# A third buffer of rectified indexer scores in the sparse stage of a hybrid decoder step

## What was changed

Three buffers of 4 KB a partition hold rectified scores, and the wait of `relu_unit` follows the ring's size. The separate tile for the 8 sample rows of the mixer (`mix_sample`) is gone: its two halves are loaded by two transfers into rows 0 to 7 of `mix_in` and of `gdnT`, which the prompt's tiles use later, and the counts of `gdn_loaded` go up by one transfer.

```diff
+RELU_RING = 3
...
-        relu = [s.sb(f"relu{i}", [P, 1024]) for i in range(2)]
+        relu = [s.sb(f"relu{i}", [P, 1024]) for i in range(RELU_RING)]
...
-        mix_s = s.sb("mix_sample", [NB, D_MODEL])
+        mix_s = [mix[0:NB, :], gdnT[0:NB, :, :].rearrange("b r n -> b (r n)")]
...
-            sp.dma_start(mix_s[:, :], d["mix"][SEQ:SEQ + NB, :]).then_inc(S["gdn_loaded"], 16)
+            for c in range(2):
+                sp.dma_start(mix_s[c], d["mix"][SEQ:SEQ + NB, 512 * c:512 * c + 512]).then_inc(S["gdn_loaded"], 16)
...
-                            sp.wait_ge(S["gdn_loaded"], 16 * (b + 1))
+                            sp.wait_ge(S["gdn_loaded"], 16 * (b + 2))
...
-                pe.wait_ge(S["gdn_loaded"], 16 * (p + 2))
+                pe.wait_ge(S["gdn_loaded"], 16 * (p + 3))
...
-                        last = pe.transpose(ps[:, b * NB:(b + 1) * NB], mix_s[:, b * P:(b + 1) * P],
+                        last = pe.transpose(ps[:, b * NB:(b + 1) * NB], mix_s[b // 4][:, (b % 4) * P:(b % 4 + 1) * P],
...
-                if k >= 2:
-                    act.wait_ge(S["acc_done"], k - 1)
-                act.activation(relu[k % 2][:, 0:c1 - c0], ps_a[place["i", t, h, n] % 3][:, 0:c1 - c0],
+                if k >= RELU_RING:
+                    act.wait_ge(S["acc_done"], k - RELU_RING + 1)
+                act.activation(relu[k % RELU_RING][:, 0:c1 - c0], ps_a[place["i", t, h, n] % 3][:, 0:c1 - c0],
...
-                src = relu[k % 2][:, 0:c1 - c0]
+                src = relu[k % RELU_RING][:, 0:c1 - c0]
```

## The computation

```python
def _indexer_scores(qi, wi, ki):                       # 16 index heads of 64
    s = jnp.einsum('...thd,...sd->...ths', qi, ki) * (IDX_DIM ** -0.5)
    return jnp.einsum('...ths,...th->...ts', jax.nn.relu(s), wi) * (N_IDX_HEADS ** -0.5)
...
sc = jnp.where(kpos[None, :] <= qpos[:, None], sc, NEG_BIG)
_, sel = lax.top_k(sc, topk)                           # topk = 256
return _sparse_attend(qb, k1[sel], v1[sel], valid, bias)   # 8 heads of 64, softmax
...
mixed = jnp.concatenate([att, gdn], axis=-1)
hp = x + mixed @ w_out                                 # then the final RMSNorm
```

## The kernel as it stood

| | |
|---|---|
| time, median of 3 runs | 3498.87 us (3490.72 to 3502.37) |
| the profiled execution: time, span | 3491.74 us, 3490.0 us |
| mean granted TensorE clock | 0.906 |
| TensorE busy | 2812.3 us (81%) |
| VectorE busy | 1915.3 us (55%) |
| ScalarE busy | 1252.6 us (36%) |
| rectifying passes, `relu`, line 2199 | 352, 276.3 us, 2075.3 to 3213.0 us |
| weighing passes after the first head, `score`, line 2306 | 330, 331.1 us |

### Its profile

One profiled execution on the slowest core, in us unless ns is written; L12 is line 12 of the kernel. 1 busy time (PEld: TensorE's weight loads), 2 busy tenths in 40 slices (PEclk: granted clock), 3 DMA queues, 4 the chain that ended last, 5 costly groups with the idle time before them and its releaser, 6 DMA issues. The chain is left out here.

```text
span 3490.0 us, 40553 instructions
## 1 busy us (share of the span) xinstructions
PE 2812.3 (81%) x15273; PEld 1855.5 (53%) x15273; DVE 1915.3 (55%) x3303; ACT 1252.6 (36%) x2102; POOL 414.2 (12%) x518
## 2 busy tenths in 40 slices
PE   6997999999998994777777358787777777877778
PEld 3443445554445453777777344455555555555555
DVE  3330112235545305555555328889897888989842
ACT  0000001221110012222222005776768576786863
POOL 0001000000004101134323101110000000000000
PEclk9998999999998997999999657898988888998889
DMA  3104222321131211011110146654433332222223
GB/s 94 58 33 110 91 91 97 103 73 42 55 109 20 85 43 53 10 31 49 43 31 20 44 94 164 162 138 123 122 85 85 80 88 76 79 67 64 79 67 106
DMA packets 259777, 267.33 MB, mean 77 GB/s; under 512 B 41075, under 2 KB 200499, under 8 KB 252398
## 3 DMA queue, kind: packets, MB, share of 16 engines
q1 hardware_dynamic: 247206, 239.06, 24.5%
q0 software_dynamic: 3840, 18.94, 1.7%
q10 hardware_dynamic: 8544, 6.83, 0.6%
HBM read 200.79 MB, written 63.98 MB: 76 GB/s over the span
## 5 line engine op out<-in xcount | busy, mean ns | idle before, releaser
L781 PE MATMUL ps_f<-hT,w_blk 128*128 128x512 f32 x1792 | 816.0, 605 | 19.9 <-DMA w_blk<-in_w_in 19.9
L781 PEld LDWEIGHTS ps_f<-hT,w_blk 128*128 128x128 f32 x1792 | 330.5, 191 | 395.9 <-issue 371.4
L2088 PE MATMUL ps_a<-kidxT,qi_tile 128*128 128x512 f32 (+3 forms) x1216 | 347.5, 426 | 120.1 <-DVE row_max L2383 76.0
L2199 ACT ACTIVATE relu<-ps_a 128x1024 f32<-128x1024 f32 (+5 forms) x352 | 276.3, 812 | 398.7 <-PE ps_a L2088 269.0
L2088 PEld LDWEIGHTS ps_a<-kidxT,qi_tile 128*128 128x128 f32 x1216 | 246.6, 219 | 202.3 <-DVE row_max L2383 95.0
L2306 DVE SCALAR_TENSOR_TENSOR score<-relu,val,score 128x1024 f32<-128x1024 f32 (+5 forms) x330 | 331.1, 1033 | 41.6 <-ACT relu L2199 33.7
L2111 PE MATMUL ps_a<-ident,logit 128*128 128x128 f32 x1088 | 168.3, 300 | 123.2 <-ACT relu L2199 58.0
L2312 DVE TENSOR_SCALAR_CACHE_REDUCE hit_dve<-score,mids 128x384 bf16<-128x384 f32 (+6 forms) x182 | 255.2, 1402 | 0.3
L2102 PE MATMUL ps_a<-keyT,q_tile 128*128 128x512 f32 (+3 forms) x640 | 207.4, 454 | 59.3 <-ACT probT L2228 33.3
L2208 ACT ACTIVATE hit_act<-score,mids 128x512 bf16<-128x512 f32 (+6 forms) x182 | 247.1, 1358 | 18.5 <-DVE half_delta L2357 17.5
L2383 DVE CUSTOM_DVE_ANT_0 logit<-ps_a,mask_bias 128x1024 f32<-128x1024 f32 (+7 forms) x192 | 170.9, 910 | 143.1 <-PE ps_a L2102 136.9
(11 more groups left out here) (434 smaller groups left out, 4202.8 us busy)
## 6 DMA issues: line engine op xcount, KB each, us to landing
w_out_blk<-in_w_out SPq DMA_DIRECT2D x272, 128.0 KB, 2.8
w_out_blk<-in_w_out SPq DMA_DIRECT2D x136, 256.0 KB, 3.0
featT<-out_stage SPq DMA_DIRECT2D x28, 1024.0 KB
qi_tile<-featT SPq DMA_DIRECT2D x56, 256.0 KB, 4.6
qi_tile<-feat_low SPq DMA_DIRECT2D x56, 256.0 KB, 5.4
w_blk<-in_w_in SPq DMA_DIRECT2D x24, 512.0 KB
feat_low<-raw SPq DMA_DIRECT2D x12, 1024.0 KB, 8.4
qkv_in<-featT SPq DMA_DIRECT2D x16, 768.0 KB
```

Of the source, the lines that this page charges most:

```text
L781: last = pe.matmul(ps[:, n, :], w_blk[:, u, b, :], hT[:, b, cols(n)], start=(b == 0), stop=(b == KB - 1))
L2088: last = pe.matmul(ps[:, c - c0:e - c0], qi[:, part, h, :], keep["kidxT"][:, c:e], start=part == 0, stop=part == 1)
L2199: act.activation(relu[k % 2][:, 0:c1 - c0], ps_a[place["i", t, h, n] % 3][:, 0:c1 - c0], ACT.Relu).then_inc(S["relu_done"], 1)
```

## Expected

VectorE's 173 us of idle time from 2075 to 3213 us was the ceiling. Gains of 15, 10 and 3 us against about 1 us gave -27 us; with 3 us left to new waits, 3498.9 - 24 = 3475 us, range 3448 to 3498.

## Timing with the edit

About level: a run takes 0.31% less time than it did.

The changed kernel takes 3483.52 us (median of 13 runs, 3476.11 to 3493.74); the kernel before, run beside it, 3494.66 us (3484.79 to 3506.74). The ratio is 0.9969, with a 95% interval of 0.9960 to 0.9979: about 11 us faster, at the edge of the 0.3% that the prediction took as the line between a gain and none. The profiled execution's span fell from 3490.0 to 3477.6 us at a clock of 0.907 (0.906 before).

What follows compares the result with a forecast made beforehand.

Steps and rivals of the forecast that it cites:

- VectorE as the tightest engine: From 2075 to 3213 us VectorE is 85% busy, the tightest engine; its idle time, 173 us, is the most to win.
- ScalarE's wait falls by over half: ScalarE's wait for weighing passes to free a ring buffer, 81.5 us from 2500 to 3213 us, falls by over half.
- VectorE's own wait for rectified scores: VectorE's direct wait for rectified scores, 33.7 us over the whole index-score stage, should lose about 15 us.
- Earlier logits: From 2500 to 3213 us, VectorE's 45.7 us wait for logits behind TensorE's transposes loses about a quarter, 10 us.
- the early tiles: The stretch before 2500 us, with smaller tiles and mostly one unit a head, adds perhaps 3 us of gain.
- The wait for the final norm's row: The first weighing pass waits 22.6 us for this row; one more transfer ahead of it costs about 1 us.
- The strongest way to slower: Idle time merely moves and denser TensorE work lowers the clock by 0.02, giving 3509 us; chance of slower 0.07.

## Looking back

### Why the prediction named the right direction and twice the gain

**What the change did.** The stretch with index scores (1137.7 us) became 11.8 us shorter, and little else moved: it began at 2075.3 us before and 2073.8 after, and the part behind it took 277.0 us before and 277.9 us after. With the ring put back to two buffers and the rest of the change kept, the kernel took 1.0007 times the time before (0.9997 to 1.0017), so the third buffer is the cause. It shortens the run because ScalarE no longer holds so long the PSUM slots that TensorE's transposes need (TensorE's wait there fell from 58.0 to 20.4 us), so the projections and logits behind the transposes are done earlier, and VectorE, the engine with the most work, waits 12.2 us less for them (75.1 us for logits and 10.7 us for projections before, 71.4 and 2.2 us after). Most of that, 8.0 us, stood at five residual adds. Before, the transposes ahead of each had waited 1.9 to 3.5 us for a rectifying pass, and the projection behind them ran in part at the lower clock: 4.81 to 5.30 us for eight matmuls at a mean clock of 0.68 to 0.75. After, all five took 3.60 us at 1.00 and no add waited. With two buffers put back the five waits returned (the adds' whole wait was 10.5 us), with four they stayed away (2.2 us). How much of each belongs to the pause itself and how much to the clock behind it was not measured apart.

**VectorE as the tightest engine: right.** The prediction took its idle time, 173 us, as the ceiling; a gain of 11 us does not test that. Halving columns in VectorE's counting passes took 85.7 us of its work and 51.5 us of the stretch, 0.60 us of time for each us of work. For ScalarE's counting passes it was 0.31 (72.6 and 22.2 us), for TensorE's index matmuls 0.26 (88.5 us of busy time and 22.8 us). Each is one run; the stretch of two kernels with two buffers differed by 0.5 us (1137.7 and 1137.2). VectorE counts most, though none of the three counts fully: the three engines wait for each other in a fixed order, and what one gives up another takes back in part. The Trainium skill, page "TensorE: Matmul & The Clock Gate", section "Architectural detail: the array is 16× 32×32, not 1× 128×128", says that the instruction queues of ScalarE and VectorE are strictly first in, first out. The trace agrees: two weighing passes whose data lay ready at 2945.2 us stood behind VectorE's 3.36 us scan and started at 2951.78 us, when it was done.

**ScalarE's wait falls by over half: right.** It fell from 127.4 to 57.7 us. But little of it was on the path. Four buffers brought it to 19.9 us, and the time did not move measurably (0.9973 of the time before, against 0.9969). In the head with a wait of 7.95 us VectorE was busy throughout with counting and top-k marks, and took 22.02 us before and 22.03 us after. The waiting moved to TensorE, whose index matmuls stood 76.0, 99.7 and 126.4 us for VectorE's logits pass with two, three and four buffers.

**The term that failed: VectorE's own wait for rectified scores, 33.7 us, was to lose about 15 us.** It did not fall: 33.7 us before, 36.1 us with three buffers, 34.2 us with four. The prediction took it and ScalarE's wait for a buffer as two ends of one lack of buffers. But at any one moment they exclude each other: ScalarE waits for a buffer when VectorE is behind, VectorE waits for scores when the ring is empty. A deeper ring helps VectorE only where ScalarE can use it to get ahead, and here what held ScalarE ahead of these waits was something else. Before, at 16 of VectorE's 24 waits (24.2 us) the rectifying pass it waited for had itself just waited for TensorE's index matmuls; at 7 (8.6 us) ScalarE came to it straight from other work of its own, mostly counting passes; at one (0.9 us) a weighing pass had held it. One of the longest:

```profile
2893.62 1.73 ACT L2199 ACTIVATE relu<-ps_a 128x1024 f32<-128x1024 f32 x2 [1.38 <-PE ps_a L2088]
2894.68 2.22 DVE L2306 SCALAR_TENSOR_TENSOR score<-relu,val,score 128x1024 f32<-128x1024 f32 x2 [3.07 <-ACT relu L2199]
```

After, it is still there:

```profile
2884.39 1.73 ACT L2201 ACTIVATE relu<-ps_a 128x1024 f32<-128x1024 f32 x2 [1.51 <-PE ps_a L2090]
2885.45 2.21 DVE L2308 SCALAR_TENSOR_TENSOR score<-relu,val,score 128x1024 f32<-128x1024 f32 x2 [3.21 <-ACT relu L2201]
```

Less work for those two engines did shorten the wait: to 28.2 us with ScalarE's counting passes over half of their columns, to 21.6 us with half of the index matmuls.

**Earlier logits, 10 us of 45.7 us from 2500 us on, and 3 us from the early tiles: right in the sum, wrong in place.** The waits for TensorE lost 12.2 us together, but 8.5 us of it stood in the residual add, which reads the projection's result and which the prediction did not list. The logits pass lost only 3.7 us: from 2500 us on its wait went from 45.7 to 44.6 us, and ahead of that from 29.4 to 26.8 us. In VectorE's order the add comes just before the next logits, so a late TensorE may show up in either row. That the sum came out near 13 us is partly luck: the lower clock behind the transposes, which had a part in the adds' waits, was no part of the forecast.

**The smaller terms: right.** The wait for the final norm's row, behind one more transfer, went from 22.6 to 23.1 us. The strongest way to slower, that denser TensorE work lowers the granted clock, did not come: the clock was 0.86 over the stretch before and after. The runs point the other way: it rose behind the transposes, where pauses went away or got shorter, and fell to 0.81 with half of the index matmuls. Without the 15 us that failed, the prediction's sum would have been 9 to 12 us, and 11 were measured.

**The number.** 24 us were forecast and 11 measured. That the forecast time, 3475 us, came within 8.5 us is luck in part: it started from 3498.87 us, the median of three runs, and from the 3494.66 us of 13 runs the same 24 us would have been 12.9 us off.

### What to carry to other kernels

A producer's wait for a free buffer and the consumer's wait for data are not two measures of one lack: before giving a deeper ring credit for the second, look at what held the producer just ahead of it (here TensorE or its own passes at 23 of 24 waits). Then look for who else needs what the waiting producer holds (here the PSUM slots), and whether that chain comes back to the fullest engine at a moment when it is idle. Count a wait as gain only where the engine that sets the pace stands still in the timeline: 70 us of ScalarE's waiting gave 11 us here, and the next 38 us nothing that could be measured. When a wait vanishes and the time stays, look one engine upstream for the same microseconds.

### What the runs showed of the hardware

A short pause of TensorE could cost more than itself. Before, at five places where the transposes had waited 1.9 to 3.5 us, the mean granted clock over the eight matmuls behind them was 0.68 to 0.75, in part at the lower of the two levels (1.2 GHz), and they took 4.81 to 5.30 us; after, the same eight took 3.60 us at 1.00 (2.4 GHz) at all five. At three of the five the transposes' wait was gone, at two 1.6 and 1.8 us of it were left. It did not come of every pause: at five other places before, behind waits of 1.6 to 1.9 us, the eight took 3.60 or 3.61 us too. The Trainium skill, page "TensorE: Matmul & The Clock Gate", section "What's actually happening", says that the throttled state is the default and that activity releases it; these places agree with it. So does the run with half of the index matmuls: with less to do, TensorE's mean clock in the stretch fell from 0.86 to 0.81, so that taking away 608 of 1216 index matmuls made their line cheaper by 132.2 us (350.1 to 217.9 us) rather than by half, 175 us, and the mean of one rose from 429 to 465 ns.
